# In each unit of an FFN the up product goes ahead of the seven gate products

## The chip, the cores and the metric

The kernel runs on one core of a Trainium2 chip. The metric is the device time of one execution in microseconds; three executions of the kernel before gave 2631.8, 2633.54 and 2634.66, median 2633.54. Engines are called by name: TensorE (PE in the profile) multiplies matrices, VectorE (DVE), ScalarE (ACT) and GpSimd (POOL) work elementwise, SyncE (SP) issues the DMA transfers.

## The reference

Two layers, each with two SwiGLU FFNs around a mixing block, on 512 positions of width 1024, in float32:

```python
for l in range(DEPTH):                      # DEPTH = 2
    x = x + 0.5 * swiglu(rms_norm(x, norm_ffn1[l]), ffn1_w_gate[l], ffn1_w_up[l], ffn1_w_down[l])
    ...                                     # RG-LRU branch, chunked attention branch, gated merge
    x = x + 0.5 * swiglu(rms_norm(x, norm_ffn2[l]), ffn2_w_gate[l], ffn2_w_up[l], ffn2_w_down[l])

def swiglu(h, w_gate, w_up, w_down):
    return (jax.nn.silu(h @ w_gate) * (h @ w_up)) @ w_down
```

D_FF is 2816, 22 tiles of 128. There are four FFNs in all; the change touches only these.

## The kernel before

Activations lie transposed: features on the 128 partitions, the 512 positions along the free dimension. Each float32 product is made from rounded high and low parts in three matmuls, (w high, x low), (w high, x high) and (w low, x high). Weights come in chunks of 128 x 1024 elements (512 KB). For each chunk SyncE loads `raw`, ScalarE rounds it to `whi` (`rounded`, L622), and GpSimd subtracts to get `wlo` (`lo`, L578); there are four slots, and ScalarE may round a chunk once TensorE has begun the chunk three before it (`chunk_begun`, AHEAD = 3). A plain chunk of four k tiles and two output tiles takes TensorE 4 x 2 x 3 = 24 matmuls of 512 columns.

An FFN begins with the gate and up products of tiles 0 and 1 (banks 0 to 3, four chunks). The other 20 tiles are done in five units of four tiles (UNITS = 5). A unit has a gate product and an up product. The gate product is one level of a Strassen scheme (Winograd's form): seven products (`strassen`, `seventh`, 24 matmuls of 256 columns each) in place of eight. Their weights are the held quarters w_a11, w_a12, w_a22 (rounded by ScalarE, low part by GpSimd) and the sums w_s2, w_s1, w_a21 (the third sum, in place) and w_s2 again (the fourth sum), which VectorE makes (L1150, L1153, L1157, L1197) and whose low parts it makes as well (`lo_sum`, L1114). In the order of TensorE: A11, S2, A12, S1, S3, S4, A22. Their moving sides are quarters of h and the four sums of h (`tees`, T1 to T4, with `t_low`, L1138). VectorE adds the seven results from PSUM into gates4 (`added`, L1204) and multiplies each finished quarter by the norm factor (`scaled`, L1208); ScalarE applies silu (L698) to it. The up product is 16 plain tile products for each of four tiles: four chunks, banks (4, 5) and (3, 7). VectorE scales its result out of PSUM (`up_scaled`, L1163) and multiplies by the gate (`up_gated`, L1169), giving act_raw.

For the down product act_raw must be split: high part act_hi by ScalarE (`act_high`, L638), low part act_lo by VectorE (`act_low`, L1072), which stands in the place of act_raw. act_hi shares its memory with w_a22, the sums of h and w_s1 and w_s2, so the split starts in the last unit only. The down product (24 chunks, L1633 to L1638) takes the tiles in order and waits for each tile's low part the first time it reads it.

Before the change TensorE takes in each unit the seven gate products and then the up product; the up product of the last unit stands between the last gate product and the down product. On VectorE the end of a unit is: last quarter added and scaled; the next unit's sums (or, in the last unit, nine low parts of act); then the up tiles scaled and gated. At the start of an FFN ScalarE rounds the four t sums, makes the norm factor (Ln, Exp), applies silu to gate tiles 0 and 1, and then rounds A11:

```python
                sums = C.now(sum_made)
                rounded_held(0, w_a11[:, :])
                rounded_sum(sums, 2, w_s2[:, :])
                rounded_held(3, w_a12)
```

Every engine runs its own program in the order written; semaphores are counted by each program in the same way.

Of the kernel before, what the change touches and what calls it, by code (L numbers as in the profile page):

```python
# [36 lines left out]
PAIR = 2 * P  # L37
# [5 lines left out]
PARTS = 7  # L43
RING_A11, RING_S2, RING_A12, RING_S1, RING_S3, RING_S4, RING_A22 = range(PARTS)
T1, T2, T3, T4 = range(4)
# [50 lines left out]
XR_CHUNKS = (KR // 2) * len(G8) + 1  # L96
UNIT_CHUNKS = PARTS + 4
FFN_CHUNKS = 4 + UNITS * UNIT_CHUNKS + (KD // 2) * len(G22)

# [75 lines left out]
def trunk(nc, x_in, w_gate1, w_up1, w_down1, w_in, rg_band, w_up_a, w_up_b, w_out, w_gate2, w_up2, w_down2,  # L175
# [5 lines left out]
    with ctx:  # L181
# [10 lines left out]
        def sem(name):  # L192
# [34 lines left out]
        u4 = u4[:, :]  # L227
        w_a22, t_hi, t_lo, w_s1, w_s2 = views(("w_a22", [P, CW], F32), ("t_hi", [P, 4, 4, HALF], F32R),
                                              ("t_lo", [P, 4, 4, HALF], F32R), ("w_s1", [P, CW], F32),
                                              ("w_s2", [P, CW], F32))  # L230
        _, hx, tf, w_a11, w_a21 = views(("pad_hx", [P, KF + FIRST, S], F32), ("hx", [P, KD, S], F32),
# [132 lines left out]
        def _(sp):  # L364
# [29 lines left out]
            def ffn(w_gate, w_up, w_down, l, f, behind_first=None):  # L394
# [17 lines left out]
                for unit in range(UNITS):  # L412
                    j = 1 + 2 * unit
                    if unit:
                        sp.wait_ge(sum_lo, ((2 * l + f) * UNITS + unit) * 4)
                        sp.wait_ge(lo_made, lows[0] - 4)
                    else:
                        sp.wait_ge(chunk_begun, AHEAD + ring_at(l, f) + (2 if behind_first else 1))
                    held(1, w_a21[:, :], j + 1, 0)
                    held(2, w_a22[:, :], j + 1, 1)  # L420
                    held(0, w_a11[:, :], j, 0)
                    held(3, w_a12, j, 1)
                    lows[0] += 3
                    for n in (j, j + 1):
                        for a, b in G8:
                            load(u_[:, bass.ds(l * KD + a, b - a), n * PAIR:(n + 1) * PAIR], (b - a, PAIR))
                pairs(w_down, KF, l, 0, KD // 2, G22)
# [127 lines left out]
        def _(pool):  # L555
# [30 lines left out]
            def ffn():  # L586
                plain(4)
                for unit in range(UNITS):
                    base = ring[0]
                    lo(w_a11[:, :])  # L590
                    ring[0] = base + RING_A12
                    lo(w_a12)
                    ring[0] = base + RING_A22
                    lo(w_a22[:, :])
                    plain(4)
                plain((KD // 2) * len(G22))
# [8 lines left out]
        def _(act):  # L605
# [70 lines left out]
            def ffn(gains, ends=False, first=None, behind=None, ahead=2):  # L676
# [15 lines left out]
                sums = C.now(sum_made)  # L692
                rounded_held(0, w_a11[:, :])
                rounded_sum(sums, 2, w_s2[:, :])
                rounded_held(3, w_a12)

                def silu(tiles, toks):
                    nc.scalar.activation(gates4[:, tiles, toks], gates4[:, tiles, toks], ACT.Silu  # L698
                                         ).then_inc(silu_made, C.made(silu_made))
# [7 lines left out]
                for unit in range(UNITS):  # L707
                    last = unit == UNITS - 1
                    rounded_sum(sums, 1, w_s1[:, :])
# [8 lines left out]
                    act.wait_ge(gate_scaled, C.next(gate_scaled))  # L718
# [3 lines left out]
                    act.wait_ge(gate_scaled, C.next(gate_scaled))  # L722
                    silu(slice(2, 4), slice(HALF, S))
                    ring()
                    act.wait_ge(gate_scaled, C.next(gate_scaled))
                    silu(slice(0, 2), slice(HALF, S))
                    ring()
                    act.wait_ge(gate_scaled, C.next(gate_scaled))
                    silu(slice(2, 4), slice(0, HALF))
                    ring()  # L730
                    C.step(sum_made, 4)
                    sums = C.now(sum_made)
                    for banks in UP_BANKS:
                        for b in banks:
                            C.step(bank_read[b])
                    if not last:
                        rounded_held(0, w_a11[:, :])
                        rounded_sum(sums, 2, w_s2[:, :])
                        rounded_held(3, w_a12)
                act.wait_ge(product, C.now(product))  # L740
                act_high(6)
                ring()
                act_high(6)
                ring()
                act_high(8)
                ring()
                act_high(2)
                if behind:
# [315 lines left out]
        def _(dve):  # L1064
# [76 lines left out]
            def ffn(l, f, gain, ends=False, behind=None):  # L1141
# [17 lines left out]

                def up_scaled(m, t, b):  # L1160

# [3 lines left out]

                def up_gated(m, t, b, silus):
                    dve.wait_ge(silu_made, silus)
                    dve.wait_ge(bank_read[b], C.now(bank_read[b]))
                    nc.vector.tensor_tensor(act_raw[:, t, :], act_raw[:, t, :], gates4[:, m, :], ALU.mult  # L1169
                                            ).then_inc(to_split, C.made(to_split))  # L1170
# [10 lines left out]
                t_low(T1, 3)  # L1181
                sums_held(0)
                t_low(T3, 1)
                third_sum()
                lo_sum(base + RING_S2, w_s2[:, :])
                t_low(T4, 4)
                C.step(t_high, 4)
                for m in range(2):
                    up_scaled(m, m, 2 + m)
                for m in range(2):  # L1190
                    up_gated(m, m, 2 + m, C.next(silu_made))

                for unit in range(UNITS):
                    last = unit == UNITS - 1
                    lo_sum(base + RING_S1, w_s1[:, :])
                    dve.wait_ge(held_loaded[3], C.next(held_loaded[3], 16))
# [16 lines left out]
                    first, second = slice(0, 2), slice(2, 4)  # L1213
                    C.step(product)
                    dve.wait_ge(product, C.next(product))
                    dve.wait_ge(bank_read[p1], C.next(bank_read[p1]))
# [18 lines left out]
                    dve.wait_ge(bank_read[p3], C.now(bank_read[p3]))  # L1235
                    scaled(first, right)
                    dve.wait_ge(product, C.next(product))
                    added(gates4[:, second, left], p4, u2).then_inc(bank_read[p4], C.made(bank_read[p4]))
                    dve.wait_ge(bank_read[p4], C.now(bank_read[p4]))
                    scaled(second, left)  # L1240
                    base += UNIT_CHUNKS
                    silus = C.next(silu_made, 4)
                    if last:
                        act_low(0, 9)
                    else:
                        sums_held(unit + 1)
                        third_sum()
                    for n, banks in enumerate(UP_BANKS):
                        t = FIRST + 4 * unit + 2 * n
                        for m in range(2):  # L1250
                            up_scaled(2 * n + m, t + m, banks[m])
                        for m in range(2):
                            up_gated(2 * n + m, t + m, banks[m], silus - 1 + n)
                        if n == 0:
                            if last:
                                act_low(9, 18)
                            else:
                                lo_sum(base + RING_S2, w_s2[:, :])
                act_low(18, KF)
                if behind:  # L1260
# [349 lines left out]
        def _(pe):  # L1610
# [158 lines left out]
            def ffn(ends=False, begins=False):  # L1769
# [307 lines left out]
```

## Time and profile before

| what | value |
|---|---|
| median of three executions | 2633.54 us |
| the profiled execution | 2630.59 us, its span 2628.8 us |
| mean granted TensorE clock | 0.993 |
| TensorE busy | 2582.2 us, 98% |
| VectorE, ScalarE, GpSimd busy | 53%, 44%, 43% |

The span runs from the first to the last instruction of the profiled execution. A busy share near 100% says that the engine sets the time except where it idles; for the others, what matters is only when they are ready.

### The profile page before, as it was taken

The page shows a single profiled execution, that of the slowest core. Times are in us where ns is not written, and L with a number is a line of the kernel's source. Part 1 is how long each engine was busy: PE and PEld are TensorE (multiplying, and loading weights), DVE is VectorE, ACT ScalarE, POOL GpSimd, SP SyncE. Part 2 cuts the span into 40 slices and gives each one's busy share as a digit, 9 for nine tenths or more (in the row PEclk, how much of TensorE's full clock was granted, in tenths as well). Part 3 has the DMA queues.
Part 4 walks back from the last instruction along what each step waited for, and adds up shares of the span by engine and source line. Part 5 has one row for each costly group of instructions (what it writes and reads, how often), then busy time and mean ns, then how long its engine had stood idle before and what let it go on. Part 6 is the DMA issues. An engine that isn't in the chain of part 4 may idle for free.

```text
span 2628.8 us, 32724 instructions
## 1 busy us (share of the span) xinstructions
PE 2582.2 (98%) x13244; PEld 2170.2 (83%) x13244; DVE 1384.7 (53%) x1949; ACT 1148.1 (44%) x1691; POOL 1139.9 (43%) x458
## 2 busy tenths in 40 slices
PE   7999999999999999999989999999999999999999
PEld 6898887878876779898879988878888778799887
DVE  7767327651345357664187771368413453676720
ACT  5334335743546443334243342467435463433421
POOL 2545544455431334545434554444453314353553
PEclk8999999999999999999999999999999999999999
DMA  4432634423323232323232423253233232242322
GB/s 131 128 96 78 224 98 113 113 90 110 92 74 92 92 104 81 112 81 104 90 113 80 129 64 101 85 133 101 83 114 92 69 101 89 88 129 65 109 88 76
DMA packets 258668, 263.76 MB, mean 100 GB/s; under 512 B 9574, under 2 KB 243174, under 8 KB 258518
## 3 DMA queue, kind: packets, MB, share of 16 engines
q1 hardware_dynamic: 253178, 251.65, 31.6%
q10 hardware_dynamic: 5340, 10.02, 1.3%
q8 instruction: 105, 1.72, 0.3%
q14 instruction: 45, 0.37, 0.0%
HBM read 252.25 MB, written 10.57 MB: 100 GB/s over the span
## 4 chain that ended last, share of the span: by engine, by line
PE 87%; DVE 9%; ACT 2%; DMA 1%; issue 1%; SPq 0%; ACTq 0%; DVEq 0%
PE ps L1633 21%; PE ps L1638 21%; PE ps L1637 21%; PE ps L1741 5%; PE ps L1746 5%; PE ps L1745 5%; PE ps L1913 1%; PE ps L1971 1%; PE ps L1986 1%; DVE scan L1437 1%; PE ps L1931 1%; PE ps L1936 1%; PE ps L1935 1%; DVE scan L1429 1%; DVE scan L1434 1%; DVE hx L1120 1%
## 5 line engine op out<-in xcount | busy, mean ns | idle before, releaser
L578 POOL TENSOR_TENSOR wlo<-raw,whi 128x1024 fp32r<-128x1024 f32 x386 | 980.6, 2550 | 1012.7 <-ACT whi L622 1012.7
L1633 PE MATMUL ps<-h_lo,whi 128*128 128x512 f32 x1632 | 639.2, 392 | 5.6 <-DVE y L1369 5.6
L1638 PE MATMUL ps<-h_hi,wlo 128*128 128x512 f32 x1632 | 636.6, 390 | 0.0
L1637 PE MATMUL ps<-h_hi,whi 128*128 128x512 f32 x1632 | 636.4, 390 | 0.0
L622 ACT ACTIVATE whi<-raw 128x1024 fp32r<-128x1024 f32 x386 | 405.0, 1053 | 519.3 <-PE ps L1633 470.1
L1633 PEld LDWEIGHTS ps<-h_lo,whi 128*128 128x128 f32 x1632 | 307.1, 188 | 74.8 <-issue 11.3
L1638 PEld LDWEIGHTS ps<-h_hi,wlo 128*128 128x128 f32 x1632 | 307.1, 188 | 64.4
L1637 PEld LDWEIGHTS ps<-h_hi,whi 128*128 128x128 f32 x1632 | 307.4, 188 | 62.7
L1633 PE MATMUL ps<-act_lo,whi 128*128 128x512 f32 x704 | 274.0, 389 | 0.0
L1638 PE MATMUL ps<-act_hi,wlo 128*128 128x512 f32 x704 | 273.9, 389 | 0.0
L1637 PE MATMUL ps<-act_hi,whi 128*128 128x512 f32 x704 | 273.9, 389 | 0.0
L578 POOL TENSOR_TENSOR wlo<-w_a,whi 128x1024 fp32r<-128x1024 f32 x40 | 111.5, 2788 | 329.8 <-ACT whi L622 329.8
L1264 DVE SCALAR_TENSOR_TENSOR x<-ps,x 128x512 f32<-128x512 f32 x32 | 22.0, 688 | 361.9 <-PE ps L1638 361.9
L1741 PE MATMUL ps<-t_lo,whi 128*128 128x256 f32 x640 | 183.0, 286 | 7.8 <-DVE wlo L1114 7.8
L1745 PE MATMUL ps<-t_hi,whi 128*128 128x256 f32 x640 | 182.5, 285 | 0.0
L1746 PE MATMUL ps<-t_hi,wlo 128*128 128x256 f32 x640 | 182.4, 285 | 0.0
L1741 PE MATMUL ps<-h_lo,whi 128*128 128x256 f32 x480 | 139.2, 290 | 23.7 <-POOL wlo L578 23.7
L1637 PEld LDWEIGHTS ps<-act_hi,whi 128*128 128x128 f32 x704 | 132.2, 188 | 27.4
L1633 PEld LDWEIGHTS ps<-act_lo,whi 128*128 128x128 f32 x704 | 132.2, 188 | 27.4
L1638 PEld LDWEIGHTS ps<-act_hi,wlo 128*128 128x128 f32 x704 | 132.2, 188 | 27.3
L622 ACT ACTIVATE whi<-w_s 128x1024 fp32r<-128x1024 f32 x60 | 63.6, 1060 | 193.3 <-PE ps L1741 92.5
L1745 PE MATMUL ps<-h_hi,whi 128*128 128x256 f32 x480 | 138.7, 289 | 0.0
(232 smaller groups left out, 4412.5 us busy)
## 6 DMA issues: line engine op xcount, KB each, us to landing
raw<-in_w_in SPq DMA_DIRECT2D x124, 512.0 KB
raw<-in_w_up SPq DMA_DIRECT2D x88, 512.0 KB
raw<-in_w_down SPq DMA_DIRECT2D x80, 512.0 KB
w_a<-in_w_gate SPq DMA_DIRECT2D x60, 512.0 KB, 5.1
tmp<-in_w_gate SPq DMA_DIRECT2D x20, 512.0 KB, 7.1
rel_band<-rel_rows ACTq DMA_DIRECT2D x1, 8192.0 KB, 39.8
raw<-in_w_up_b SPq DMA_DIRECT2D x16, 512.0 KB
raw<-in_w_out SPq DMA_DIRECT2D x16, 512.0 KB
```

Of the source, the lines that this page charges most:

```text
L578: nc.gpsimd.tensor_tensor(wlo[:, s, :], src, whi[:, s, :].bitcast(F32), ALU.subtract).then_inc(lo_made, 1)
L622: nc.scalar.activation(whi[:, s, :], src, ACT.Copy).then_inc(hi_made, C.made(hi_made))
L1120: nc.vector.tensor_scalar(hx[:, t, :], x[:, t, :], gain(t), None, ALU.mult).then_inc(t_step, C.made(t_step))
L1429: nc.vector.tensor_tensor(scan[:, m, :], scan[:, m, :], gate[:, m % 2, :], ALU.subtract).then_inc(diff_made, C.made(diff_made))
L1434: nc.vector.tensor_tensor(scan[:, n, :], scan[:, n, :], u[:, n, :], ALU.mult).then_inc(scan_step, C.made(scan_step))
L1437: nc.vector.tensor_tensor_scan(scan[:, n, :], r[:, n, :], scan[:, n, :], 0.0, ALU.mult, ALU.add).then_inc(scan_step, C.made(scan_step))
L1633: ins = pe.matmul(ps[:, b, :], w_hi, x_lo, start=start, stop=False)
L1637: pe.matmul(ps[:, b, :], w_hi, x_hi, start=False, stop=False)
L1638: return pe.matmul(ps[:, b, :], w_lo, x_hi, start=False, stop=stop)
L1741: ins = pe.matmul(to, w_hi, x_lo[:, kk, :], start=m == kk == 0, stop=False)
L1745: pe.matmul(to, w_hi, x_hi[:, kk, :], start=False, stop=False)
L1746: ins = pe.matmul(to, w_lo, x_hi[:, kk, :], start=False, stop=m == 1 and kk == KD // 2 - 1)
```

## The change

On every engine the up product of a unit comes ahead of its seven gate products. The gatings (`up_gated`) of all four tiles come together after the last quarter of the gate. In the last unit, in which no product stands between the last gate product and the down product, ScalarE and VectorE split the first act tiles between the last two gate quarters, and the others behind the last product; the four up tiles are scaled once w_a11 and w_a21, whose memory they take, are done with. The held weights w_s1 and w_s2 move from behind the t sums to ahead of them in memory, so that they lie under act tiles 2 to 5. SyncE issues the loads of the up chunks ahead of those of the held quarters.

```diff
 # memory
-        w_a22, t_hi, t_lo, w_s1, w_s2 = views(...)
+        w_a22, w_s1, w_s2, t_hi, t_lo = views(...)
 # SyncE, in each unit
+                    for n in (j, j + 1):
+                        for a, b in G8:
+                            load(u_[...], (b - a, PAIR))
                     if unit:
                         sp.wait_ge(sum_lo, ((2 * l + f) * UNITS + unit) * 4)
-                        sp.wait_ge(lo_made, lows[0] - 4)
+                        sp.wait_ge(lo_made, lows[0] - UPS)
                     ...
                     held(1, w_a21[:, :], j + 1, 0)
 # GpSimd, in each unit
+                    plain(UPS)
                     lo(w_a11[:, :])
                     ...
-                    plain(4)
 # ScalarE, behind the silus of tiles 0 and 1
-                rounded_held(0, w_a11[:, :])
-                rounded_sum(sums, 2, w_s2[:, :])
-                rounded_held(3, w_a12)
+                ring(AHEAD)
 # ScalarE, in each unit
+                    ring()
+                    ...
+                    rounded_held(0, w_a11[:, :])
+                    rounded_sum(sums, 2, w_s2[:, :])
+                    rounded_held(3, w_a12)
                     rounded_sum(sums, 1, w_s1[:, :])
                     ...
                     silu(slice(0, 2), slice(0, HALF))
                     rounded_held(2, w_a22[:, :])
                     ring()
                     silu(slice(2, 4), slice(HALF, S))
                     ring()
-                    silu(slice(0, 2), slice(HALF, S))
-                    ring()
-                    silu(slice(2, 4), slice(0, HALF))
-                    ring()
+                    if last:
+                        ring()
+                        act_high(2)
+                        silu(slice(0, 2), slice(HALF, S))
+                        act_high(2)
+                        silu(slice(2, 4), slice(0, HALF))
+                    else:
+                        silu(slice(0, 2), slice(HALF, S))
+                        ring()
+                        silu(slice(2, 4), slice(0, HALF))
 # ScalarE, behind the units
+                act_high(2)
                 act.wait_ge(product, C.now(product))
-                act_high(6)
-                ring()
-                act_high(6)
-                ring()
-                act_high(8)
-                ring()
-                act_high(2)
+                act_high(KF - 6)
 # VectorE, in each unit
+                    if not last:
+                        for m in range(2):
+                            up_scaled(t + m, UP_BANKS[0][m])
+                    lo_sum(base + RING_S2, w_s2[:, :])
+                    if not last:
+                        for m in range(2):
+                            up_scaled(t + 2 + m, UP_BANKS[1][m])
                     lo_sum(base + RING_S1, w_s1[:, :])
                     ...
+                    if last:
+                        dve.wait_ge(product, C.now(product))
+                        dve.wait_ge(sum_lo, C.now(sum_lo))
+                        for m in range(4):
+                            up_scaled(t + m, UP_BANKS[m // 2][m % 2])
                     ...
                     scaled(first, right)
+                    if last:
+                        act_low(0, 2)
                     ...
                     scaled(second, left)
+                    if last:
+                        act_low(2, 4)
+                    for m in range(4):
+                        up_gated(t + m, m, C.next(silu_made, 4) - 1 if m == 0 else C.now(silu_made))
-                    if last:
-                        act_low(0, 9)
-                    else:
+                    if not last:
                         sums_held(unit + 1)
                         third_sum()
-                    ...
-                act_low(18, KF)
+                act_low(4, KF)
 # TensorE
                 for unit in range(UNITS):
-                    strassen()
                     for banks in UP_BANKS:
                         pair(G8, KD, banks, h_hi, h_lo, for_dve, False)
+                    strassen()
```

## Rows read from the trace of the kernel before

In a row of windows stand the window and its length in us, the busy time of PE, PEld, DVE, ACT and POOL with the instructions, the granted clock, DMA's share and GB/s. In a timeline stand the start and the duration in us, engine, line, operation, output <- input, count, and in brackets the idle time before it and who ended it.

**Rows 1.** The page, busy time: engine, us (share of the span), instructions.

```profile
PE 2582.2 (98%) x13244; PEld 2170.2 (83%) x13244; DVE 1384.7 (53%) x1949; ACT 1148.1 (44%) x1691; POOL 1139.9 (43%) x458
```

**Rows 2.** TensorE's longest waits: for whom, us in total, times, longest.

```profile
PE ps L1741 <- POOL wlo L578: 23.7, 4, 11.8
PE ps L1741 <- DVE wlo L1114: 7.8, 4, 2.3
```

**Rows 3.** TensorE's waits for VectorE in 905 to 1000 us and in 2255 to 2300 us.

```profile
PE ps L1741 <- DVE wlo L1114: 2.0, 1, 2.0
...
PE ps L1741 <- DVE wlo L1114: 2.3, 1, 2.3
```

**Rows 4.** Windows: four first gate products, a last one, and the up product behind it.

```profile
45.52:69.57 24.05, 22.68 (x169) 22.47 (x169) 22.61 (x22) 9.78 (x11) 8.11 (x4) 0.90 0.08 24
985.07:1010.58 25.51, 23.47 (x168) 23.27 (x169) 22.19 (x22) 10.05 (x12) 7.35 (x4) 0.87 0.14 43
1347.71:1373.24 25.53, 23.41 (x168) 23.20 (x169) 22.17 (x22) 10.08 (x12) 7.37 (x4) 0.87 0.15 44
2288.17:2312.20 24.03, 21.73 (x169) 21.43 (x169) 22.56 (x22) 9.78 (x11) 8.12 (x4) 0.93 0.09 25
...
217.18:237.33 20.15, 20.15 (x170) 20.15 (x168) 13.40 (x16) 9.12 (x11) 5.97 (x3) 1.00 0.08 27
237.33:259.12 21.79, 21.79 (x99) 18.03 (x98) 19.39 (x21) 15.51 (x26) 13.68 (x6) 1.00 0.33 109
```

**Rows 5.** Windows of half clock in the second and the first FFN.

```profile
985.80:989.00 3.20, 3.20 (x18) 3.20 (x17) 3.20 (x4) 2.87 (x3) 0.79 (x1) 0.50 0.01 3
...
992.60:995.90 3.30, 3.30 (x17) 3.30 (x17) 3.30 (x6) 0.67 (x1) 0.00 (x0) 0.50 0.02 5
...
37.00:50.00 13.00, 4.48 (x21) 4.48 (x22) 10.66 (x11) 8.93 (x11) 3.67 (x2) 0.50 0.03 6
```

**Rows 6.** Timeline of ScalarE at the second FFN's start.

```profile
980.47 1.15 ACT L688 ACTIVATE gates<-gates 128x512 f32<-128x512 f32 x2
981.53 1.04 ACT L622 ACTIVATE whi<-w_a 128x1024 fp32r<-128x1024 f32 x1
```

**Rows 7.** GpSimd at the second FFN's start.

```profile
982.65 2.37 POOL L578 TENSOR_TENSOR wlo<-w_a,whi 128x1024 fp32r<-128x1024 f32 x1 [14.73 <-ACT whi L622]
```

**Rows 8.** VectorE at the second FFN's start.

```profile
982.86 3.24 DVE L1153 TENSOR_TENSOR w_s<-w_s,w_a 128x1024 f32<-128x1024 f32 x1
...
988.29 3.38 DVE L1114 TENSOR_TENSOR wlo<-w_s,whi 128x1024 fp32r<-128x1024 f32 x1
```

**Rows 9.** ScalarE in the last unit of the first FFN.

```profile
227.46 0.63 ACT L698 ACTIVATE gates<-gates 128x512 f32<-128x512 f32 x1 [3.09 <-DVE gates L1208]
...
240.61 3.22 ACT L638 ACTIVATE act_hi<-act_raw 128x512 fp32r<-128x512 f32 x6
```

**Rows 10.** VectorE in the last unit of the first FFN.

```profile
221.82 1.23 DVE L1114 TENSOR_TENSOR wlo<-w_a,whi 128x1024 fp32r<-128x1024 f32 x1 [0.29 <-ACT whi L622]
...
226.73 0.69 DVE L1208 TENSOR_TENSOR gates<-gates,square 128x512 f32<-128x512 f32 x1
...
232.38 0.68 DVE L1204 TENSOR_TENSOR square<-ps,square 128x512 f32<-128x512 f32 x1
233.09 1.34 DVE L1208 TENSOR_TENSOR gates<-gates,square 128x512 f32<-128x512 f32 x1
...
249.93 2.89 DVE L1072 TENSOR_TENSOR act_lo<-act_raw,act_hi 128x512 fp32r<-128x512 f32 x1
...
253.35 1.27 DVE L1163 TENSOR_TENSOR act_raw<-ps,square 128x512 f32<-128x512 f32 x2
...
255.75 5.50 DVE L1072 TENSOR_TENSOR act_lo<-act_raw,act_hi 128x512 fp32r<-128x512 f32 x9
```

**Rows 11.** GpSimd in the last unit of the first FFN.

```profile
231.49 2.40 POOL L578 TENSOR_TENSOR wlo<-raw,whi 128x1024 fp32r<-128x1024 f32 x1
...
238.50 2.86 POOL L578 TENSOR_TENSOR wlo<-raw,whi 128x1024 fp32r<-128x1024 f32 x1
```

More of the change, by code:

```diff
@@ L43 @@
 PARTS = 7
-RING_A11, RING_S2, RING_A12, RING_S1, RING_S3, RING_S4, RING_A22 = range(PARTS)
+UPS = 4
+RING_A11, RING_S2, RING_A12, RING_S1, RING_S3, RING_S4, RING_A22 = range(UPS, UPS + PARTS)
 T1, T2, T3, T4 = range(4)
@@ L96 @@
 XR_CHUNKS = (KR // 2) * len(G8) + 1
-UNIT_CHUNKS = PARTS + 4
+UNIT_CHUNKS = UPS + PARTS
 FFN_CHUNKS = 4 + UNITS * UNIT_CHUNKS + (KD // 2) * len(G22)
@@ L227, in trunk @@
         u4 = u4[:, :]
-        w_a22, t_hi, t_lo, w_s1, w_s2 = views(("w_a22", [P, CW], F32), ("t_hi", [P, 4, 4, HALF], F32R),
-                                              ("t_lo", [P, 4, 4, HALF], F32R), ("w_s1", [P, CW], F32),
-                                              ("w_s2", [P, CW], F32))
+        w_a22, w_s1, w_s2, t_hi, t_lo = views(("w_a22", [P, CW], F32), ("w_s1", [P, CW], F32), ("w_s2", [P, CW], F32),
+                                              ("t_hi", [P, 4, 4, HALF], F32R), ("t_lo", [P, 4, 4, HALF], F32R))
         _, hx, tf, w_a11, w_a21 = views(("pad_hx", [P, KF + FIRST, S], F32), ("hx", [P, KD, S], F32),
@@ L413, in ffn @@
                     j = 1 + 2 * unit
+                    for n in (j, j + 1):
+                        for a, b in G8:
+                            load(u_[:, bass.ds(l * KD + a, b - a), n * PAIR:(n + 1) * PAIR], (b - a, PAIR))
                     if unit:
                         sp.wait_ge(sum_lo, ((2 * l + f) * UNITS + unit) * 4)
-                        sp.wait_ge(lo_made, lows[0] - 4)
+                        sp.wait_ge(lo_made, lows[0] - UPS)
                     else:
@@ L423, in ffn @@
                     lows[0] += 3
-                    for n in (j, j + 1):
-                        for a, b in G8:
-                            load(u_[:, bass.ds(l * KD + a, b - a), n * PAIR:(n + 1) * PAIR], (b - a, PAIR))
                 pairs(w_down, KF, l, 0, KD // 2, G22)
@@ L692, in ffn @@
                 sums = C.now(sum_made)
-                rounded_held(0, w_a11[:, :])
-                rounded_sum(sums, 2, w_s2[:, :])
-                rounded_held(3, w_a12)
+                ring(AHEAD)
                 def silu(tiles, toks):
+                    act.wait_ge(gate_scaled, C.next(gate_scaled))
                     nc.scalar.activation(gates4[:, tiles, toks], gates4[:, tiles, toks], ACT.Silu
@@ L708, in ffn @@
                     last = unit == UNITS - 1
+                    ring()
+                    for banks in UP_BANKS:
+                        for b in banks:
+                            C.step(bank_read[b])
+                    rounded_held(0, w_a11[:, :])
+                    rounded_sum(sums, 2, w_s2[:, :])
+                    rounded_held(3, w_a12)
                     rounded_sum(sums, 1, w_s1[:, :])
@@ L717, in ffn @@
                     rounded_sum(sums, 4, w_s2[:, :])
-                    act.wait_ge(gate_scaled, C.next(gate_scaled))
                     silu(slice(0, 2), slice(0, HALF))
@@ L721, in ffn @@
                     ring()
-                    act.wait_ge(gate_scaled, C.next(gate_scaled))
                     silu(slice(2, 4), slice(HALF, S))
                     ring()
-                    act.wait_ge(gate_scaled, C.next(gate_scaled))
-                    silu(slice(0, 2), slice(HALF, S))
-                    ring()
-                    act.wait_ge(gate_scaled, C.next(gate_scaled))
-                    silu(slice(2, 4), slice(0, HALF))
-                    ring()
+                    if last:
[8 more added lines that the diff above has]
+                        silu(slice(2, 4), slice(0, HALF))
                     C.step(sum_made, 4)
                     sums = C.now(sum_made)
[L733 to L739, printed above, removed]
-                act.wait_ge(product, C.now(product))
-                act_high(6)
-                ring()
-                act_high(6)
-                ring()
-                act_high(8)
-                ring()
-                act_high(2)
+                act_high(2)
+                act.wait_ge(product, C.now(product))
+                act_high(KF - 6)
                 if behind:
@@ L1158, in third_sum, with up_scaled @@
                                             ).then_inc(sum_made, C.made(sum_made))
-                def up_scaled(m, t, b):
+                def up_scaled(t, b):
                     dve.wait_ge(for_dve, C.next(for_dve))
@@ L1164, in up_scaled, with up_gated @@
                                             ).then_inc(bank_read[b], C.made(bank_read[b]))
-                def up_gated(m, t, b, silus):
+                def up_gated(t, m, silus):
                     dve.wait_ge(silu_made, silus)
-                    dve.wait_ge(bank_read[b], C.now(bank_read[b]))
+                    for b in (2, 3, *UP_BANKS[0], *UP_BANKS[1]):
+                        dve.wait_ge(bank_read[b], C.now(bank_read[b]))
                     nc.vector.tensor_tensor(act_raw[:, t, :], act_raw[:, t, :], gates4[:, m, :], ALU.mult
@@ L1181, in ffn @@
                 t_low(T1, 3)
-                sums_held(0)
                 t_low(T3, 1)
-                third_sum()
-                lo_sum(base + RING_S2, w_s2[:, :])
                 t_low(T4, 4)
@@ L1188, in ffn @@
                 for m in range(2):
-                    up_scaled(m, m, 2 + m)
+                    up_scaled(m, 2 + m)
                 for m in range(2):
-                    up_gated(m, m, 2 + m, C.next(silu_made))
+                    up_gated(m, m, C.next(silu_made))
+                sums_held(0)
+                third_sum()
                 for unit in range(UNITS):
                     last = unit == UNITS - 1
+                    t = FIRST + UPS * unit
+                    if not last:
[5 more added lines that the diff above has]
+                            up_scaled(t + 2 + m, UP_BANKS[1][m])
                     lo_sum(base + RING_S1, w_s1[:, :])
@@ L1240, in ffn @@
                     scaled(second, left)
+                    if last:
+                        act_low(2, 4)
+                    for m in range(4):
+                        up_gated(t + m, m, C.next(silu_made, 4) - 1 if m == 0 else C.now(silu_made))
                     base += UNIT_CHUNKS
-                    silus = C.next(silu_made, 4)
-                    if last:
-                        act_low(0, 9)
-                    else:
+                    if not last:
                         sums_held(unit + 1)
                         third_sum()
[L1248 to L1258, printed above, removed]
-                act_low(18, KF)
+                act_low(4, KF)
                 if behind:
```

## The prediction

> **What bounds the kernel now.** The page comes first: TensorE is busy 98% of the span [rows 1], so other engines matter only where TensorE waits for them. The view of waits names those places: four waits for GpSimd's low part of a weight chunk, 23.7 us, and four for VectorE's low part of a weight sum, 7.8 us, all at L1741, a gate product [rows 2]. In the two stretches of [rows 3] there is one wait of each kind. All eight lie in the first unit of an FFN. In the windows by stage the seven products take 20.15 us in a later unit, which TensorE fills, and 24.05, 25.51, 25.53 and 24.03 us in the first units of the four FFNs [rows 4]. So the first units lose 99.12 - 80.60 = 18.5 us behind their start: 7.8 us of waits for VectorE, and the rest at half clock (a granted clock of 0.50, 1.2 GHz, in 37 to 50 us and twice in the second FFN [rows 5]). The fourth FFN gives the price of one such stretch: 3.88 us of excess less 2.3 us of wait [rows 3, 4] is 1.6 us; the second agrees, with two: 5.36 - 2.0 = 3.36 us. The 23.7 us of waits for GpSimd lie ahead of these stages and come on top. Of the down product no wait shows: its splits (22 tiles, high part by ScalarE, low part by VectorE) have the last up product's 21.8 us [rows 4] in front of it.
>
> **The head of an FFN.** The up product of unit 0 (four chunks, 21.8 us) now comes ahead of the seven. Does the wait for GpSimd go? In the second FFN ScalarE runs the silus of tiles 0 and 1 from 980.47, rounds w_a11 from 981.53 [rows 6], GpSimd makes the low part from 982.65 to 985.02 [rows 7], and TensorE starts at 985.07. The wait is for ScalarE, busy with the norm, not for a sum. In the new order ring(AHEAD) stands exactly where the rounding of w_a11 stood, behind the same two silus, and the first up chunk is made in the same two steps. So the 23.7 us stay, now in front of the up product: worth 0. The wait for VectorE does go: the second chunk was w_s2, whose sum stood behind GpSimd's operation (982.86, 3.24 us) and whose low part came at 988.29 + 3.38 us [rows 8]. The second chunk is now another raw one, wanted 5.44 us (a quarter of 21.79, [rows 4]) after the first, and its high part (about 1.05 us) is rounded straight after the first; GpSimd needs 2.4 us more. Gain 7.8 us. The half clock that follows the first wait stays, since that wait stays; its work is only of another shape. It costs 1.6 us in three FFNs and about 2.4 in the first (some 4.9 us of work under half clock, from 45.5 on, against stretches of 3.3 us that cost 1.6 [rows 4, 5]), 7.2 us together. The second half-clock stretch of the second and third FFN should go with the second wait. Excess 18.5 less 7.2 that stays: the head gains 11.3 us. Lower bound 7.8 (every half clock stays); upper bound 18.5.
>
> **The middle.** Units still alternate up and seven products, and ScalarE's order of roundings is the same. On VectorE the four gatings now stand ahead of the next unit's three weight sums. GpSimd is then busy with up chunks. At worst each gating waits for one of its operations, 4 x (0.6 + 2.4) = 12 us behind the last quarter (+1.8 into the up product), and two sums of 3.3 us follow [rows 8, 10, 11]: w_s2 is ready 20.4 us into the up product. TensorE wants its low part at 21.8 + 2.9 = 24.7, and high and low part take 1.05 + 1.2, so it is in time by 2 us; without the port waits by some 14. Hidden. The held loads now stand behind the next unit's four up loads on SP's queue. These wait for low parts made during the up product, hence before the condition of the held loads (the fourth weight sum) is met; in unit 0 they are some 8 us later and have the whole up product. Nothing. The added waits of VectorE on its own banks are met on arrival.
>
> **The tail of an FFN.** Here the cover goes: the down product starts when the seventh product ends. I write times from the start of the last unit's first product (217.18 in the first FFN, the seventh ends at +20.15, each takes 2.88). Added in front is the scaling of the four up tiles, 4 x 0.64 = 2.5 us [rows 10], behind S3's low part, which ends at +5.9, to +8.4. Then the queue is as before but late: low part of S4 to +10.3, first gate quarter scaled at +11.7 (before +10.2, [rows 10]), silu 1 to +12.3 (0.63, [rows 9]), w_a22 rounded to +13.3, GpSimd's low part +13.4 to +15.8, wanted at +17.3: still hidden. GpSimd then takes down chunk D0, +15.8 to +18.2.
>
> One mechanism decides what follows. An operation of VectorE with both inputs in SBUF waits until GpSimd's running operation ends: L1208 took 1.34 us at 233.09, while GpSimd ran 231.49 to 233.89, and 0.69 at 226.73 with GpSimd idle; a low part took 2.89 us at 249.93 against 5.50 / 9 = 0.61 [rows 10, 11]. One that reads PSUM does not wait (L1204, 0.68 us at 232.38 beside the same GpSimd operation). The lock also makes GpSimd wait (2.86 instead of 2.40, [rows 11]), so that with both queues full they take turns, one VectorE operation for each of GpSimd's.
>
> So: the second quarter's scaling (request +15.9) waits for D0's low part, ends +18.7; silu 2 to +19.3, D1 rounded +20.35, D2 +21.3 (ScalarE's roundings stand in front of its act splits), high parts of tiles 0 and 1 to +22.4, silu 3 +22.9, tiles 2 and 3 +24.0. GpSimd: D1 +20.4 to +22.8, D2 behind it. VectorE: low part 0 waits for D1, ends +23.35; low part 1 waits for D2, ends +26.3; then the last quarter, added and scaled to +27.6; low parts 2 and 3 at +28.3 and +28.9; silu 4 at +28.3; four gatings to +31.4; low part 4 at +32.0 and then one per 0.61. TensorE starts tile 0 at +23.35, 1 at +26.3, 2 at +28.3, ends 3 at +29.7 (0.68 per tile, three matmuls) and the second half of the chunk at +32.4; low part 4 is there. Without waits the chunk would end at 20.15 + 5.44 = +25.6. Stall 6.8 us. D3 is rounded behind sixteen more high parts (3.22 / 6 = 0.54 each [rows 9]), about +38 to +39, low part +41.5, wanted at +43.3: just hidden. With the idle time of 3.2 us followed by further waits, a second half-clock stretch may fall on work: 0 to 1.6 us; I take 0.4. Tail 7.2 us, four times 28.8.
> Lower bound: if VectorE never waits for GpSimd, the same chain gives low part 0 at +20.5, 2 at +23.1, the chunk's end at +27.2, a stall of 1.6 us (6.4 in all). Upper bound: D3 late by 2 and two half-clock stretches, 12 us each, 48.
>
> The Trainium skill (SBUF — State Buffer, Who interferes with whom) says that a VectorE instruction with two SBUF inputs and a GpSimd instruction that reads SBUF exclude each other, and whoever issues first holds the port for its whole length. By that rule the tail is the 6.8 us chain and speaks against the change; without it the tail is the 1.6 us chain and the change 4.9 us faster. The trace sides with the rule, by the 2.89 against 0.61 us above.
>
> **Sum.** 2630.6 (the profiled execution; its span is 2628.8) - 11.3 + 28.8 = 2648.1. The median of the runs is 2633.5, 2.9 above that execution, so I predict 2651.0, 0.7% slower.
>
> **Rivals.**
> (a) The tail is nearly hidden, 1.6 to 3.5 us. For it: without port waits only 1.6 us remain, and the order could fall luckily at +15.8, where the two requests lie 0.1 us apart. Against: even with that tie won, low parts 0 and 1 meet D1 and D2, and I get 6.1 us. 2633.5 - 11.3 + 6.4 to 14: 2628.6 to 2636.2. Chance 0.11.
> (b) It gets faster, because the tail costs almost nothing. The place is the first down chunk, the price at most 1.5 us a tail, and that is the point from which it decides (11.3 - 5.3 = 6.0 = 4 x 1.5). VectorE must then never wait for GpSimd, and low part 0 must come with the last product's end. 2633.5 - 11.3 + 0 to 6: 2622.2 to 2628.2. Against it are the durations of 2.9 us in [rows 10]. Chance 0.05.
> (c) The tail is worse: D3 or D4 arrives late as well, or half clock covers the first two down chunks, 9 to 12 us a tail: 2633.5 - 11.3 + 36 to 48, 2658 to 2670. For it: only 1.8 us in hand at D3, and a port wait there costs 0.6 to 2.4. Against: GpSimd has slack at each later chunk. Chance 0.17.
> (d) The change moves a wait into the middle units (w_s2, 16 units at up to 1 us): 2651 to 2667. The 2 us in hand at worst speak against it. Chance 0.04.
> (e) The change does more at the head than I read: the wait for GpSimd goes as well, because the first up chunk is loaded long before and might be split in time. 2633.5 - 11.3 - 23.7 + 28.8 = 2627.3. ScalarE's written order speaks against it. Chance 0.03.
> My forecast, 5 to 9 us a tail, 2642 to 2658: 0.60.
>
> A measurement of this kernel tells about 0.2%, 5.3 us, from no change. Faster by more (below 2628.2): (b) and most of (e), 0.07. Within (to 2638.8): (a), 0.11. Slower: 0.82. The range leaves out (b), (e), two thirds of (a) and the far ends of (c) and (d): 2634 to 2662.
>
> **What would show it.** Right: at four FFN starts a wait of an up matmul (L1633) for GpSimd, 23 to 25 us in all; no wait for L1114; seven products of 20.15 us in every unit; at four FFN ends waits for act_lo, three or so each, 5 to 8 us together, with act_lo operations of 2.9 us beside GpSimd's; a first down chunk of some 9 us plus 3 us idle ahead of it. Wrong: act_lo waits below 3 us a tail, a head wait that shrinks, waits at L1741 in middle units, or half clock in many more stretches.

## The result and the profile after

The changed kernel takes 2653.74 us (median of four runs, 2650.07 to 2656.07), the kernel before 2634.1 beside it: ratio 1.0075, 95% interval 1.0057 to 1.0092, 0.75% slower. The prediction was 2651.0. The profiled execution has a span of 2648.2 us against 2628.8, 19.4 us more. The lines of the changed kernel are shifted by a few: the up and down matmul of L1633 is L1634, the gate products are L1742 to L1747, act_lo is L1068, the gatings are L1166, scaling of a gate quarter L1212.

The page of the changed kernel, busy time, and the longest waits of TensorE (for whom, us in total, times, longest), which answer to [rows 1, 2]:

```profile
PE 2589.9 (98%) x13244; PEld 2170.8 (82%) x13244; DVE 1396.7 (53%) x1949; ACT 1147.3 (43%) x1691; POOL 1122.6 (42%) x458
```

```profile
PE ps L1634 <- POOL wlo L578: 25.5, 4, 12.5
PE ps L1634 <- DVE act_lo L1068: 18.6, 12, 3.0
PE ps L1634 <- DVE y L1370: 4.3, 2, 3.1
```

The four waits for GpSimd are still there, now of an up matmul. The four waits for a weight sum are gone, and twelve waits for act_lo have come, three in each FFN.

Windows of the changed kernel: the first up product of each FFN, then a stage of seven products in a middle unit (all sixteen such stages of units 0 to 3 take 20.15 us):

```profile
46.26:69.54 23.28, 23.27 (x96) 19.18 (x97) 16.29 (x9) 4.24 (x4) 14.61 (x5) 0.93 0.32 91
991.00:1014.52 23.52, 23.52 (x97) 19.27 (x98) 17.19 (x12) 4.24 (x4) 14.62 (x5) 0.93 0.32 90
1358.97:1382.93 23.96, 23.96 (x96) 19.64 (x97) 16.36 (x9) 4.24 (x4) 14.19 (x5) 0.91 0.31 88
2303.46:2325.38 21.92, 21.92 (x97) 18.13 (x97) 17.22 (x12) 4.25 (x4) 14.64 (x5) 1.00 0.33 97
...
1098.40:1118.55 20.15, 20.15 (x170) 20.15 (x168) 12.29 (x14) 9.12 (x11) 5.97 (x3) 1.00 0.24 73
```

Against 21.79 us undisturbed [rows 4] these lose 92.68 - 87.16 = 5.5 us, all of it at half clock, where the first units lost 18.5 before. In the fourth FFN nearly nothing is lost, 0.13 us, though the wait ahead of it, 3.26 us, is as long as the second FFN's. Less the 1.8 us by which the waits ahead of them grew (25.5 against 23.7), the head gained 11.2 us. The growth lies in the first and the third FFN, where the low part of the first up chunk took GpSimd 3.35 and 3.34 us, against 2.34 for w_a11 before: a low part of a t sum was running on VectorE when it came due. In the other two it took 2.38. GpSimd in the third FFN:

```profile
1355.58 3.34 POOL L578 TENSOR_TENSOR wlo<-raw,whi 128x1024 fp32r<-128x1024 f32 x1 [14.84 <-ACT whi L622]
```

Windows from the start of the last unit's first product to the end of the first down chunk:

```profile
237.30:270.57 33.27, 28.66 (x194) 25.91 (x192) 26.58 (x32) 17.34 (x27) 9.90 (x4) 0.90 0.14 47
1182.27:1215.83 33.56, 28.58 (x194) 25.97 (x192) 26.86 (x32) 17.63 (x28) 9.91 (x4) 0.90 0.13 41
1550.69:1583.86 33.17, 29.09 (x193) 26.35 (x192) 27.01 (x33) 18.14 (x29) 10.89 (x4) 0.90 0.13 41
2493.14:2526.61 33.47, 28.56 (x193) 25.93 (x192) 26.77 (x32) 17.55 (x27) 9.91 (x4) 0.90 0.13 40
...
261.00:267.60 6.60, 4.95 (x12) 2.93 (x11) 6.57 (x9) 3.05 (x6) 1.64 (x1) 0.50 0.36 120
```

The seven products and a chunk are 20.15 + 5.44 = 25.6 us of work. The tails lose 7.7, 8.0, 7.6 and 7.9 us, 31.1 in all. So 31.1 - 11.2 = 19.9 us, and the span grew by 19.4.

The last unit of the first FFN shows how. TensorE in the changed kernel, the three matmuls that waited:

```profile
260.57 0.47 PE L1634 MATMUL ps<-act_lo,whi 128*128 128x512 f32 x1 [2.96 <-DVE act_lo L1068]
...
263.24 0.79 PE L1634 MATMUL ps<-act_lo,whi 128*128 128x512 f32 x1 [1.36 <-DVE act_lo L1068]
...
265.18 0.80 PE L1634 MATMUL ps<-act_lo,whi 128*128 128x512 f32 x1 [0.28 <-DVE act_lo L1068]
```

ScalarE, two roundings (chunks D1 and D2) and the first two act splits:

```profile
256.39 1.99 ACT L622 ACTIVATE whi<-raw 128x1024 fp32r<-128x1024 f32 x2
258.29 1.14 ACT L638 ACTIVATE act_hi<-act_raw 128x512 fp32r<-128x512 f32 x2
```

GpSimd, the low parts of D0, D1 and D2:

```profile
252.86 2.41 POOL L578 TENSOR_TENSOR wlo<-raw,whi 128x1024 fp32r<-128x1024 f32 x1
...
257.51 2.36 POOL L578 TENSOR_TENSOR wlo<-raw,whi 128x1024 fp32r<-128x1024 f32 x1 [2.24 <-ACT whi L622]
...
259.84 2.80 POOL L578 TENSOR_TENSOR wlo<-raw,whi 128x1024 fp32r<-128x1024 f32 x1
```

VectorE, a gate quarter scaled, then low parts of act, of which each of the first two takes the rest of a GpSimd operation and its own 0.6 us:

```profile
253.22 2.60 DVE L1212 TENSOR_TENSOR gates<-gates,square 128x512 f32<-128x512 f32 x1
...
258.93 1.49 DVE L1068 TENSOR_TENSOR act_lo<-act_raw,act_hi 128x512 fp32r<-128x512 f32 x1 [1.78 <-ACT act_hi L638]
...
260.35 2.84 DVE L1068 TENSOR_TENSOR act_lo<-act_raw,act_hi 128x512 fp32r<-128x512 f32 x1
...
263.11 0.68 DVE L1208 TENSOR_TENSOR gates<-ps,square 128x512 f32<-128x512 f32 x1
...
264.43 1.29 DVE L1068 TENSOR_TENSOR act_lo<-act_raw,act_hi 128x512 fp32r<-128x512 f32 x2
```

In the last unit of the third FFN the gate quarter's scaling and GpSimd's D0 came due at the same moment, and VectorE went first. VectorE and GpSimd there:

```profile
1566.61 0.69 DVE L1212 TENSOR_TENSOR gates<-gates,square 128x512 f32<-128x512 f32 x1
...
1570.41 5.27 DVE L1068 TENSOR_TENSOR act_lo<-act_raw,act_hi 128x512 fp32r<-128x512 f32 x2 [0.29 <-ACT act_hi L638]
```

```profile
1566.61 8.53 POOL L578 TENSOR_TENSOR wlo<-raw,whi 128x1024 fp32r<-128x1024 f32 x3
```

The quarter took 0.69 us and not 2.60, and TensorE's first wait was 2.06 us and not 2.96; but D1 and D2 followed on GpSimd without a pause, both low parts of act met them, and the tail lost 7.6 us all the same.

### The profile page after: what moved, and what is told of

Its sections match the earlier page's. It is cut to its first block, busy times and chain, and to the rows that moved or that the text cites. A ratio compares the mean times of both kernels' runs of the same rounds, so it can differ in the third digit from the quotient of the medians.

```text
span 2648.2 us, 32904 instructions
## 1 busy us (share of the span) xinstructions
PE 2589.9 (98%) x13244; PEld 2170.8 (82%) x13244; DVE 1396.7 (53%) x1949; ACT 1147.3 (43%) x1691; POOL 1122.6 (42%) x458
## 4 chain that ended last, share of the span: by engine, by line
PE 87%; DVE 8%; ACT 3%; issue 1%; DMA 1%; POOL 0%; ACTq 0%; SPq 0%; DVEq 0%
PE ps L1634 21%; PE ps L1638 21%; PE ps L1639 21%; PE ps L1747 5%; PE ps L1746 5%; PE ps L1742 5%; PE ps L1914 1%; PE ps L1972 1%; PE ps L1987 1%; DVE scan L1438 1%; PE ps L1932 1%; PE ps L1937 1%; PE ps L1936 1%; DVE scan L1430 1%; DVE act_lo L1068 1%
## 5 line engine op out<-in xcount | busy, mean ns | idle before, releaser
L1634 PE MATMUL ps<-h_lo,whi 128*128 128x512 f32 x1632 | 641.2, 393 | 30.1 <-POOL wlo L578 25.5
L1634 PEld LDWEIGHTS ps<-h_lo,whi 128*128 128x128 f32 x1632 | 308.5, 189 | 101.2 <-POOL wlo L578 27.2
L1634 PE MATMUL ps<-act_lo,whi 128*128 128x512 f32 x704 | 279.2, 397 | 18.6 <-DVE act_lo L1068 18.6
L578 POOL TENSOR_TENSOR wlo<-w_a,whi 128x1024 fp32r<-128x1024 f32 x40 | 101.9, 2547 | 277.2 <-ACT whi L622 277.2
L1742 PE MATMUL ps<-t_lo,whi 128*128 128x256 f32 x640 | 181.1, 283 | 0.0
L1747 PE MATMUL ps<-t_hi,wlo 128*128 128x256 f32 x640 | 181.1, 283 | 0.0
L1634 PEld LDWEIGHTS ps<-act_lo,whi 128*128 128x128 f32 x704 | 134.2, 191 | 51.8 <-DVE act_lo L1068 12.6
L1166 DVE TENSOR_TENSOR act_raw<-act_raw,gates 128x512 f32<-128x512 f32 x88 | 172.2, 2013 | 0.9 <-DVE act_raw L1159 0.9
L1747 PE MATMUL ps<-h_hi,wlo 128*128 128x256 f32 x480 | 135.8, 283 | 0.0
```

What stands on the lines that cost most here:

```text
L578: nc.gpsimd.tensor_tensor(wlo[:, s, :], src, whi[:, s, :].bitcast(F32), ALU.subtract).then_inc(lo_made, 1)
L1634: ins = pe.matmul(ps[:, b, :], w_hi, x_lo, start=start, stop=False)
L1742: ins = pe.matmul(to, w_hi, x_lo[:, kk, :], start=m == kk == 0, stop=False)
L1747: ins = pe.matmul(to, w_lo, x_hi[:, kk, :], start=False, stop=m == 1 and kk == KD // 2 - 1)
```

## The experiments

All times are medians; ratios are against the kernel before, run beside each on the same chip. It took 2632.17 us beside experiments 1 to 4 and 2631.86 beside 5 to 8, some 2 us less than the 2634.1 beside the changed kernel, so a difference from the changed kernel is given both by the medians and against the kernel before.

**1. GpSimd's operations in the tail made short.** On the changed kernel:

```diff
-                plain((KD // 2) * len(G22))
+                plain(AHEAD, 16)          # low part of 16 columns of 1024
+                plain((KD // 2) * len(G22) - AHEAD)
```

> The changed kernel, in which GpSimd's low part of the first three chunks of each down product is made of 16 columns instead of 1024; the other columns of these low parts are left out. Theory of the port (the prediction's): VectorE's low parts and gatings at an FFN's end wait for GpSimd's operations; with these short, the first down chunk ends 1.6 to 2.5 us behind its undisturbed time instead of the 7.6 to 8.0 us seen after the change, four times 5.5 to 6.2 us: 2627 to 2633 us. Rival, the order alone (ScalarE's roundings in front of the act splits and VectorE's own chain make the stall, GpSimd has no part in it): 2650 to 2656 us, act_lo waits of 18 us as after the change.

Measured 2632.35 us, ratio 1.0007 (0.9997 to 1.0016): 21.4 us less than the changed kernel by the medians, 19.5 against the kernel before; the profiled spans, 2648.2 and 2630.5 us, lie 17.7 apart. Windows from the last unit's first product to the end of the first down chunk, two of the four:

```profile
238.16:265.37 27.21, 26.14 (x194) 24.64 (x193) 20.61 (x30) 16.16 (x25) 3.48 (x4) 1.00 0.15 50
...
1541.45:1568.71 27.26, 26.18 (x194) 24.64 (x192) 20.57 (x30) 16.20 (x25) 4.01 (x4) 1.00 0.15 49
```

VectorE of this kernel, the same gate quarter and the same low parts as above:

```profile
254.07 0.69 DVE L1213 TENSOR_TENSOR gates<-gates,square 128x512 f32<-128x512 f32 x1
...
257.88 1.29 DVE L1069 TENSOR_TENSOR act_lo<-act_raw,act_hi 128x512 fp32r<-128x512 f32 x2 [0.83 <-ACT act_hi L639]
```

Nothing of VectorE's or ScalarE's order was touched, and 2.60 us became 0.69, two low parts in 4.25 us became two in 1.29, and the tail's loss 1.6 us. So of 31.1 us in the four tails 6.5 belong to the order of the splits and 24.6 to the port and the half clock that its waits bring (the granted clock is 1.00 in these windows). The rival, by which GpSimd has no part, falls. The time did not fall by the whole 24.6 us. With the first chunks through sooner, the fourth down chunk is late, and waits for GpSimd rise from four to eight, 3.2 us more. And the first up products took 23.97, 23.21, 24.52 and 23.52 us, with no wait in them: 2.5 us more at half clock than in the changed kernel. The last 1.2 us between the spans were not traced to a place.

```profile
PE ps L1635 <- POOL wlo L578: 28.7, 8, 12.5
PE ps L1635 <- DVE act_lo L1069: 4.3, 8, 0.8
```

**2. The first up chunk rounded earlier.** On the changed kernel:

```diff
                 ring(ahead - 1)
+                ring(1)
                 for j in (T3, T2, T1, T4):
 ...
-                ring(AHEAD)
+                ring(AHEAD - 1)
```

> The changed kernel, in which ScalarE rounds the first up chunk of unit 0 ahead of the high parts of the t sums instead of behind the silus of tiles 0 and 1. Theory (the wait at an FFN's head, 25.5 us in four, is ScalarE's order): the wait goes in the second to fourth FFN; in the first the second chunk, rounded behind the silus, is awaited some 6.5 us; 19 us less wait and 3 to 5 us less half clock: 2629 to 2633 us. Rival, the chunk itself is late (its load or its slot): the rounding only waits longer where it now stands and nothing is gained or the t sums come later: 2652 to 2660 us.

Measured 2633.41 us, ratio 1.0004 (0.9994 to 1.0013): 20.3 us less by the medians, 18.4 against the kernel before. Its waits of TensorE:

```profile
PE ps L1635 <- DVE act_lo L1069: 18.3, 12, 3.0
PE ps L1635 <- ACT square L660: 7.9, 2, 6.8
...
PE ps L1635 <- POOL wlo L578: 1.8, 1, 1.8
```

The wait at the head was ScalarE's order and went; the tail's stayed as it was. The new wait I had not named as such: bank 4, into which the first up tile goes, holds the sum of squares until ScalarE's Ln (L660) has read it, at 40.67 us in the first FFN. The expected 6.5 us of wait in the first FFN came, for this reason and not for the second chunk.

**3. The same edit on the kernel before, for w_a11.**

```diff
                 ring(ahead - 1)
+                rounded_held(0, w_a11[:, :])
                 for j in (T3, T2, T1, T4):
 ...
                 sums = C.now(sum_made)
-                rounded_held(0, w_a11[:, :])
```

> The kernel before, in which ScalarE rounds w_a11 of unit 0 ahead of the high parts of the t sums. Theory (in the old order the head is bound by VectorE's sum w_s2, whose low part comes at a time that the first product does not set): the first product starts up to 3.3 us (11.8 in the first FFN) earlier and the second as late as before, so the wait for GpSimd turns into a longer one for VectorE: 2630 to 2635 us. Rival, each removed wait is worth its time: 23.7 us less, 2609 to 2613 us.

Measured 2635.12 us, ratio 1.0013 (1.0004 to 1.0023), 0.12 us above the range of the theory. No gain, rather a small loss: the waits for GpSimd are gone, and others stand in their place.

```profile
PE ps L1741 <- DVE wlo L1114: 23.6, 4, 6.5
PE ps L1741 <- DVE gates L1179: 11.5, 4, 8.2
```

In the old order the sum w_s2 bounds the head whatever the first product does; the first product in turn waits until VectorE has scaled gate tile 0 out of its bank (L1179). The low part of w_s2 does not come earlier for GpSimd's earlier operation: in the second FFN it ends 26.65 us behind the start of VectorE's scaling of x (hx), against 26.54 in the kernel before. The operation falls on that scaling and makes it 2.15 us longer, and the sum behind it (L1153), which took 3.24 us beside GpSimd [rows 8], takes 1.23. GpSimd and VectorE of this kernel:

```profile
967.30 2.40 POOL L578 TENSOR_TENSOR wlo<-raw,whi 128x1024 fp32r<-128x1024 f32 x1 [7.54 <-ACT whi L622]
969.70 2.53 POOL L578 TENSOR_TENSOR wlo<-w_a,whi 128x1024 fp32r<-128x1024 f32 x1
```

```profile
966.91 7.59 DVE L1120 TENSOR_SCALAR hx<-x,par 128x512 f32<-128x512 f32 x8
...
986.78 1.23 DVE L1153 TENSOR_TENSOR w_s<-w_s,w_a 128x1024 f32<-128x1024 f32 x1
...
990.19 3.37 DVE L1114 TENSOR_TENSOR wlo<-w_s,whi 128x1024 fp32r<-128x1024 f32 x1
```

The eight of hx stand beside two GpSimd operations here and beside one in the kernel before. So one operation of GpSimd costs VectorE's chain about 2 us at either place. The same row in the kernel before:

```profile
965.13 5.44 DVE L1120 TENSOR_SCALAR hx<-x,par 128x512 f32<-128x512 f32 x8
```

**4. Half of the up product on either side.** The first pair of up tiles goes ahead of the seven products, the second behind; on the kernel before, TensorE's part:

```diff
+                pair(G8, KD, UP_BANKS[0], h_hi, h_lo, for_dve, False)
                 for unit in range(UNITS):
                     strassen()
-                    for banks in UP_BANKS:
-                        pair(G8, KD, banks, h_hi, h_lo, for_dve, False)
+                    pair(G8, KD, UP_BANKS[1], h_hi, h_lo, for_dve, False)
+                    if unit < UNITS - 1:
+                        pair(G8, KD, UP_BANKS[0], h_hi, h_lo, for_dve, False)
```

The other engines follow: two up chunks ahead of w_a11 in unit 0 and two behind w_a22 in the last unit; in the last unit the first pair is scaled once w_a11 and w_a21 are done with; the third down chunk is the only one rounded between the act splits.

> The kernel before, in which only the first pair of up tiles of each unit (two chunks, 10.9 us) is put ahead of the seven gate products, the second pair stays behind them; so 10.9 us of up product cover the head and 10.9 us the tail. Theory (head and tail are separate terms, 11 us gained and 31 us lost): the head keeps its gain, since the first low part of a sum is wanted 13.8 us into the unit, and the tail needs no more than 8 us of cover: 2621 to 2626 us, no waits for act_lo. Rival, the tail needs the whole 21.8 us (act splits and gatings in all 24 us of VectorE): 2630 to 2645 us with waits for act_lo.

Measured 2622.87 us, ratio 0.9967 (0.9954 to 0.9980). Faster than both kernels: the head keeps its gain (its first up pairs and first seven products lose 8.1 us at half clock and nothing in waits, where the first units lost 18.5, so 10.4 us are gained) and no wait for act_lo is left. What is left in the tail is the fourth down chunk, 0.7 us from the matmul before to its first instead of 0.23:

```profile
274.25 0.50 PE L1644 MATMUL ps<-act_lo,whi 128*128 128x512 f32 x1 [0.29 <-POOL wlo L583]
```

ScalarE rounds it behind the high parts of the last two act tiles, which wait for VectorE:

```profile
268.94 1.23 ACT L643 ACTIVATE act_hi<-act_raw 128x512 fp32r<-128x512 f32 x2 [6.58 <-DVE act_raw L1171]
...
270.31 2.96 ACT L627 ACTIVATE whi<-raw 128x1024 fp32r<-128x1024 f32 x3
```

**5 to 7. The half version with the two small edits.** Five has the edit of experiment 2 (`ring(1)` ahead of the t sums); six rounds the fourth down chunk earlier; seven has both.

```diff
                 act_high(6)
                 ring()
-                act_high(KF - 6)
+                act_high(KF - 8)
+                ring()
+                act_high(2)
 ...
-                    ring(len(G22) - (AHEAD if ends and j == KD // 2 - 1 else 0))
+                    ring(len(G22) - (1 if j == 0 else 0) - (AHEAD if ends and j == KD // 2 - 1 else 0))
```

> The half version (first pair of up tiles ahead of the seven products, second pair behind), in which ScalarE also rounds the first up chunk of unit 0 ahead of the high parts of the t sums. Theory (the wait at the head is ScalarE's order, worth as much here as on the changed kernel, where it gave 20.3 us): 2602 to 2607 us. Rival, a later link takes its place (with 10.9 us of up product in front, the low part of w_s2 is late once the head starts earlier): waits of the second product of 2 to 4 us each, 2612 to 2620 us.

Measured 2607.77 us, ratio 0.9910 (0.9895 to 0.9925), 15.1 us less than the half version and just outside the range of the theory. The rival's late link is there but small (below).

> The half version, in which the fourth chunk of the down product is rounded ahead of the high parts of the last two act tiles instead of behind them. In the half version TensorE waited 0.66 to 0.69 us less one spacing for that chunk in each tail, and started it about 0.6 us late in each. Theory: these go, 2.3 us in four: 2619.5 to 2622 us. Rival, GpSimd's earlier operation makes a low part of act late in turn: 2622 to 2626 us, with waits for act_lo.

Measured 2621.57 us, ratio 0.9957 (0.9943 to 0.9972). Its trace shows no wait for GpSimd but the four at the heads (23.6 us), so the late chunk is mended, but against 2622.87 us the times do not tell the two apart.

> The half version with both: first up chunk of unit 0 rounded ahead of the t sums, fourth down chunk ahead of the last two act tiles. Theory, the two add, at opposite ends of an FFN: 2600 to 2605 us. Rival, as for the version with the early up chunk alone: 2610 to 2618 us.

Measured 2604.23 us, ratio 0.9896 (0.9881 to 0.9910): 1.0% faster than the kernel before, 1.8% below the changed one by the ratios. Its waits of TensorE:

```profile
PE ps L1647 <- ACT square L665: 8.1, 2, 7.0
...
PE ps L1755 <- POOL wlo L583: 2.1, 4, 0.5
PE ps L1755 <- DVE wlo L1119: 0.9, 3, 0.3
PE ps L1647 <- POOL wlo L583: 0.9, 1, 0.9
```

At the head only the bank of the sum of squares is left, 7.0 us in the first FFN. Of the seven products behind it the second waits for w_s2 (VectorE) by 0.3 us and less, the last for w_a22 (GpSimd) by 0.5 us.

**8. The memory part of the change alone**, w_s1 and w_s2 ahead of the t sums, on the kernel before:

```diff
-        w_a22, t_hi, t_lo, w_s1, w_s2 = views(...)
+        w_a22, w_s1, w_s2, t_hi, t_lo = views(...)
```

> The kernel before with one part of the change alone: w_s1 and w_s2 lie ahead of the t sums in memory. Theory: nothing reads or writes more, and the act splits begin only behind the last product: within 0.1% of the kernel before, 2630 to 2635 us. Rival, the place matters by itself: a change of more than 0.2%.

Measured 2632.38 us, ratio 1.0002 (0.9992 to 1.0012). The place costs and gives nothing.

## Why the prediction was right, and where its sizes were off

- **The head's wait for GpSimd stays.** It did, in the same four places; experiments 2 and 3 show the reason that was given, ScalarE's order. "Worth 0" missed a little: it grew by 1.8 us, 0.8 in the first FFN and 1.0 in the third. The prediction had taken 2.4 us for the low part of the first up chunk; it took 3.35 and 3.34 in these two, behind an operation of VectorE.
- **The wait for the sum w_s2 goes.** It did, all of 7.8 us. The half clock left behind it cost 5.5 us and not 7.2; the head gained 11.2 us where 11.3 were predicted: two misses, 1.7 and 1.8 us, that cancel, which is luck.
- **The middle is hidden.** Units 0 to 3 show 20.15 us. The four gatings took 9.11 us in all, from 217.19 on in the first FFN, three of them behind a GpSimd operation (2.9 us each) and the fourth at once (0.7), where 12 were set as the worst. w_s2 was ready 13.2 us into the up product and not 20.4, and no wait came of it.
- **The tail's chain.** From the start of the last unit's first product, predicted and measured (first FFN, at 237.30): second quarter scaled +18.7 and +18.5; D2 rounded +21.3 and +21.1; first down matmul +23.35 and +23.3; tile 1 +26.3 and +25.9; tile 2 +28.3 and +27.9. Each link and its cause is in the rows above, and experiment 1 takes the cause away: its chunk ends at +27.2, where the prediction's lower bound had it.
- **The step that was mis-sized is the tail's half clock.** I took 0.4 us. The stretch at 0.50 clock covers all of 261.0 to 267.6. From tile 2 on, 18 matmuls are left, 4.1 us at 0.227 each; they took 265.18 to 270.57, 5.4 us: 1.3 us lost. The chunk ends at +33.3 and not +32.4 + 0.4; four tails cost 31.1 us, not 28.8. Waits are 18.6 us of the 31.1, 4.1 to 5.0 a tail, where I had named 5 to 8: slowed matmuls of tiles 0 and 1 fill part of the time in which the chain is awaited.
- **The fourth down chunk** was called just hidden, with 1.8 us in hand, and was: it shows no wait in the changed kernel. Experiments 1 and 4, in which TensorE is at it sooner, find it late.
- The rivals: the lucky order at D0 that (a) names came about in the third FFN. It brought the loss to 7.6 us and not to 6.1, since low parts 0 and 1 met D1 and D2, as the argument against (a) says, and half clock came on top. (b) needed VectorE never to wait for GpSimd, which only experiment 1 comes near. Of (c), half clock covered the first down chunk and not the second, and no chunk behind it was late. (e) fell, but its idea, the chunk split ahead of the silus, is experiment 2. (d) did not come.

The Trainium skill (SBUF — State Buffer, Who interferes with whom) calls the shared port an exclusive lock held for a whole instruction. The traces agree: a low part of act takes 0.61 us alone and 2.84 beside GpSimd, and 24.6 us of the change's 31.1 in the tails went when GpSimd's operations shrank.

## What to carry to other kernels

Work without dependences of its own is cover; moving it from one end of a stage to the other uncovers what it hid, so read what lies behind it at both ends, and ask how much of it each end needs: here half of the 21.8 us on each side served both, with waits of 0.3 us and less left at the tail. A removed wait is worth its time only if the next link is not as late: the rounding of the first chunk, moved forward in the same way, gave 18 to 20 us on the changed kernel and nothing on the one before. A price taken from one stage's sum can hold by two misses that cancel, so compare term by term. Before VectorE's work is put where it is waited for, see what GpSimd does then.

## What the runs showed of the hardware

- VectorE's operations with one input in SBUF and a scalar (hx, L1120) wait for GpSimd too: eight of them took 3.24 us with GpSimd idle (27.73 us in the kernel before), 5.44 with one GpSimd operation and 7.59 with two (experiment 3). I had counted on two-input operations alone. The Trainium skill (SBUF — State Buffer, Who interferes with whom) names tensor_scalar among the operations that can enter the two-port modes and so take the shared pair; these three durations agree.
- With both queues full, VectorE and GpSimd took turns: low parts of act ended at 260.4 and 263.2, GpSimd's operations at 259.9 and 262.6. Where both came due at 1566.61, VectorE's ran in its 0.69 us and GpSimd's took 2.97.
- In the four tails of the changed kernel an idle time of TensorE of 2.06 to 2.96 us, with waits of 1.36 to 1.74 and 0.28 us behind it, was followed by 6.6 us or more at a granted clock of 0.50; in experiment 1, with waits of 0.8 us at most in the same place, the clock stayed at 1.00. The length of an idle time alone does not tell what follows: behind one of 3.26 us the clock was 0.93 in the second FFN's first up product and 1.00 in the fourth's, in one execution.
